# Weights converted to bfloat16 by GpSimd's DMAs, with the norm's weight moved into x

## The edit

GpSimd's queue issues DMAs that read float32 weights from HBM and write bfloat16 straight into the resident weights: all of w_in in 13 pieces, and the lower half of w_out (the attention rows) in two. The upper half of w_out, which needs the group norm's weight, still lands in float32 (three buffers) and is cast by VectorE alone. The norm's weight comes in as a table `nwb` of 128 x 1024 and is multiplied into x, together with the reciprocal root mean square, on VectorE. In the prologue VectorE also does the second half of the rotation, which GpSimd did; in the loop GpSimd keeps it. The sums of squares of x run one tile further ahead.

```diff
-        wslot = [st[0], st[1], st[2], st[3], xr[0], xr[1], xr[2], Pff, gates, ys]
+PIECES = [(C_QK, 512, c, 2) for c in (0, 2, 4, 6)] + [(c0, 512, c, 4) for c0 in (C_V, C_SQ) for c in (0, 4)]
+PIECES += [(C_SKV, 256, 0, 8)] + [(c0, 512, c, 4) for c0 in (C_RG, C_SG) for c in (0, 4)]
...
         # SyncE
-            def load_w(matrix, c0):
...
+            def load_wr(c):
+                if c >= 3:
+                    sp.wait_ge(v_cast, c - 2)
+                sp.dma_start(out=wr[c % 3][:, :], in_=wout_d[c * 128:(c + 1) * 128, :]).then_inc(dwr[c], 16)
...
         # TensorE, project, tile 0
-                        if k < half:
-                            pe.wait_ge(v_cast, casts_done(last) - half + k + 1)
-                        if k >= half:
-                            pe.wait_ge(g_cast, casts_done(last) - half + k - half + 1)
+                        for m, piece in enumerate(PIECES):
+                            if piece[0] == c0 and piece[2] == c:
+                                pe.wait_ge(dw[m], 16)
...
         # VectorE
-            def cast(n):
-                half = PIECES[n][4] // 2
-                dve.wait_ge(dw[piece_slot(n)], 16 * slot_turn(n))
-                for k in range(half):
-                    out, landed, scale = cast_operands(n, k)
-                    dve.tensor_scalar(out, landed, scale, None, ALU.mult, ALU.bypass).then_inc(v_cast, 1)
+            def cast_wr(c):
+                dve.wait_ge(dwr[c], 16)
+                dve.tensor_scalar(w_out_bf[:, c, :], wr[c % 3][:, :], par[:, P_RW + c:P_RW + c + 1], None, ALU.mult,
+                                  ALU.bypass).then_inc(v_cast, 1)
+
+            def norm_x(t):
+                dve.wait_ge(a_rs, t + 1)
+                if t == 0:
+                    dve.wait_ge(d_nwb, 16)
+                dve.scalar_tensor_tensor(xn[t % 2][:, :], xs[t % NXS][:, :], ss[t % 2][:, 2:3], nwb[:, :], ALU.mult,
+                                         ALU.mult).then_inc(v_xn, 1)
...
+            def rotate_early(f):
+                rotate(f)
+                dve.wait_ge(v_rot, f + 1)
+                a, b, o = halves(t1), halves(t2), halves(qkr[f % 5])
+                dve.tensor_tensor(o[:, :, 0, :], a[:, :, 0, :], b[:, :, 1, :], ALU.subtract).then_inc(v_qkr, 1)
+                dve.tensor_tensor(o[:, :, 1, :], a[:, :, 1, :], b[:, :, 0, :], ALU.add).then_inc(v_qkr, 1)
...
             for t in range(NT):
                 f = t + LEAD
                 if f < NT:
                     rotate(f)
-                if t == 0:
-                    cast(sg[0])
-                    cast(sg[1])
+                if f + 2 < NT:
+                    norm_x(f + 2)
                 mask_ret(t)
...
         # GpSimd
-            def cast(n):
-            def scale_x(t):
...
+            win = win_d.rearrange("(c p) n -> p c n", p=128)
+            for n, (c0, cols, first, chunks) in enumerate(PIECES):
+                pool.dma_start(out=w_in_bf[:, first:first + chunks, c0:c0 + cols],
+                               in_=win[:, first:first + chunks, c0:c0 + cols]).then_inc(dw[n], 16)
+            wout = wout_d.rearrange("(c p) n -> p c n", p=128)
+            for hf in range(2):
+                pool.dma_start(out=w_out_bf[:, 4:8, hf * 512:(hf + 1) * 512],
+                               in_=wout[:, 4:8, hf * 512:(hf + 1) * 512]).then_inc(dwo[hf], 16)
```

More of the change, by code:

```diff
@@ L30 @@
 NXT = 7
[L32 to L60, removed]
+P_RW, P_QW, P_KW, P_SK, P_RB, P_ID, P_MC, P_N = 0, 4, 68, 132, 140, 396, 524, 652
+PIECES = [(C_QK, 512, c, 2) for c in (0, 2, 4, 6)] + [(c0, 512, c, 4) for c0 in (C_V, C_SQ) for c in (0, 4)]
+PIECES += [(C_SKV, 256, 0, 8)] + [(c0, 512, c, 4) for c0 in (C_RG, C_SG) for c in (0, 4)]
 def _t5_bucket_np(n):
@@ L114, in build_nc @@
     rope_d = din("rope", [SEQ, 512])
+    nwb_d = din("nwb", [128, D_MODEL])
     out_d = nc.dram_tensor("out", [SEQ, D_MODEL], F32, kind="ExternalOutput").ap()
@@ L140, in build_nc @@
         EBp = sb("EBp", [128, 8, 128])
-        st = [sb(f"st{i}", [128, D_MODEL]) for i in range(4)]
+        wr = [sb(f"wr{i}", [128, D_MODEL]) for i in range(3)]
+        nwb = sb("nwb", [128, D_MODEL])
         xs = [sb(f"xs{i}", [128, D_MODEL]) for i in range(NXS)]
@@ L213, in build_nc @@
         drt = [sem(f"rope_in{i}") for i in range(4)]
-        dw = [sem(f"weights_in{i}") for i in range(10)]
+        dw = [sem(f"weights_in{i}") for i in range(len(PIECES))]
+        dwo = [sem(f"wout_swa_in{i}") for i in range(2)]
+        dwr = [sem(f"wout_ret_in{i}") for i in range(4)]
         d_xT = [sem(f"xT_in{i}") for i in range(2)]
@@ L219, in build_nc @@
         d_mTr, d_mTs = sems("mT_ret mT_swa")
-        d_par, d_ohb = sems("par_in ohb_in")
+        d_par, d_ohb, d_nwb = sems("par_in ohb_in nwb_in")
         d_out = [sem(f"out{i}") for i in range(2 * NXR)]
@@ L229, in build_nc @@
         (v_set, v_ident, v_oh, v_rb, v_rbm, v_xT, v_rot, v_redq, v_redk, v_qn, v_kn, v_sT, v_T, v_Tb, v_bn, v_ag, v_y, v_den,
-         v_rec, v_ms, v_ot, v_qkw, v_mt, v_kwq, v_ebc, v_ebp, v_cast) = sems(
+         v_rec, v_ms, v_ot, v_qkw, v_mt, v_kwq, v_ebc, v_ebp, v_cast, v_xn, v_qkr) = sems(
             "dve_set dve_ident dve_oh dve_rb dve_rbm dve_xT dve_rot dve_redq dve_redk dve_qn dve_kn dve_sT dve_T dve_Tb dve_bn "
-            "dve_ag dve_y dve_den dve_rec dve_ms dve_ot dve_qkw dve_mt dve_kwq dve_EBc dve_EBp dve_cast")
-        g_set, g_xn, g_qkr, g_p, g_mr, g_gs, g_cast = sems(
-            "pool_set pool_xn pool_qkr pool_P pool_mr pool_gs pool_cast")
+            "dve_ag dve_y dve_den dve_rec dve_ms dve_ot dve_qkw dve_mt dve_kwq dve_EBc dve_EBp dve_cast "
+            "dve_xn dve_qkr")
+        g_set, g_qkr, g_p, g_mr, g_gs = sems("pool_set pool_qkr pool_P pool_mr pool_gs")
         def rot_view(table):
@@ L259, in wait_qnT, with wait_xn, wait_qkr @@
                 engine.wait_ge(d_qnT[t % 2], 16 * ((t - LEAD) // 2 + 1))
[L261 to L267, removed]
+        def wait_xn(engine, t):
+            engine.wait_ge(v_xn, t + 1)
+        def wait_qkr(engine, f):
+            if f < LEAD:
+                engine.wait_ge(v_qkr, 2 * f + 2)
+            else:
+                engine.wait_ge(g_qkr, 2 * (f - LEAD) + 2)
         def sp_program(sp):
@@ L271, in load_x @@
                 if t >= NXS:
-                    sp.wait_ge(g_xn, t - NXS + 1)
+                    wait_xn(sp, t - NXS)
                 sp.dma_start(out=xs[t % NXS][:, :], in_=x_d[t * 128:(t + 1) * 128, :]).then_inc(dx[t % NXS], 16)
             def load_xr(t):
[L277 to L281, removed]
+                if t >= NXR:
                     sp.wait_ge(d_out[2 * (t % NXR)], 16 * (t // NXR))
@@ L307, in turn_x @@
             def turn_x(t):
-                sp.wait_ge(g_xn, t + 1)
+                wait_xn(sp, t)
                 if t >= NXT:
@@ L313, in turn_qk @@
             def turn_qk(f):
-                sp.wait_ge(g_qkr, 2 * f + 2)
+                wait_qkr(sp, f)
                 if f > LEAD:
@@ L340, in sp_program @@
             sp.dma_start(out=par[:, :], in_=par_d).then_inc(d_par, 16)
+            sp.dma_start(out=nwb[:, :], in_=nwb_d).then_inc(d_nwb, 16)
             load_x(1)
-            load_w(0, C_QK)
+            load_x(2)
             load_rot(0)
-            load_x(2)
-            load_rot(1)
             load_x(3)
[L347 to L351, removed]
+            for t in range(1, 4):
+                load_rot(t)
             load_x(4)
+            load_x(5)
             load_rot(4)
-            load_w(0, C_RG)
-            load_x(5)
-            load_w(0, C_SG)
             turn_x(LEAD + 1)
             load_x(6)
-            load_w(1, 0)
             load_xr(0)
+            for c in range(3):
+                load_wr(c)
             load_rot(5)
-            load_w(1, 512)
             for t in range(NT):
@@ L372, in sp_program @@
                     load_xr(t + 1)
+                if f + 2 < NT:
+                    turn_x(f + 2)
                 if f < NT:
                     turn_qk(f)
-                if f + 2 < NT:
-                    turn_x(f + 2)
                 if t > 0:
@@ L381, in sp_program @@
                     turn_qn(f)
+                if t == 0:
+                    load_wr(3)
                 if t > 0:
@@ L391, in transpose_x @@
             def transpose_x(t):
-                pe.wait_ge(g_xn, t + 1)
+                wait_xn(pe, t)
                 if t == 2 or t == 3:
@@ L405, in project @@
                     if t == 0:
-                        last = [m for m in pieces_of(0, c0) if PIECES[m][3] <= c][-1]
-                        half = PIECES[last][4] // 2
-                        k = c - PIECES[last][3]
-                        if k < half:
-                            pe.wait_ge(v_cast, casts_done(last) - half + k + 1)
-                        if k >= half:
-                            pe.wait_ge(g_cast, casts_done(last) - half + k - half + 1)
+                        for m, piece in enumerate(PIECES):
```

(118 more changed lines are left out.)

## What the kernel has to compute

```python
h = rms_norm(x, norm_w)
proj = einsum('bsd,de->bse', h, w_in)
rq, rk, rv, rg, sq, sk, sv, sg = split(proj)       # 256 256 512 512 512 128 128 512 columns
ro = retention(rotary(rq), rotary(rk), rv)          # 4 heads, chunks of 128
ro = group_norm(ro) * ret_norm_w * silu(rg)
so = sliding_window_attention(rms_norm(sq, q_norm_w), rms_norm(sk, k_norm_w), sv, sinks, rel_bias)
so = so * silu(sg)                                  # 8 heads, window 128
x = x + einsum('bse,ed->bsd', concatenate([ro, so]), w_out)
```

## Baseline

| | |
|---|---|
| time, median of 3 runs | 338.99 us (338.44 to 340.87) |
| profiled execution | 341.53 us, span of the slowest core 340.0 us (all cores 332.1 to 340.0) |
| TensorE matmul busy | 281.6 us (83%) |
| VectorE busy | 200.2 us (59%) |
| GpSimd busy | 185.2 us (54%) |
| ScalarE busy | 170.5 us (50%) |
| DMA | 56.61 MB, 167 GB/s on average |

### Profiler output for the unedited kernel

The page is one execution under the profiler, slowest core; times in us unless marked ns, Lnnn a source line. Parts: engine busy times, 40 slices in busy tenths (PEclk is TensorE's granted clock), DMA queues, the critical chain, the costliest instruction groups (busy, mean ns, idle before and its releaser), DMA issues.

```text
span 340.0 us, 7064 instructions; the slowest of 8 cores (332.1 to 340.0 us)
## 1 busy us (share of the span) xinstructions
PE 281.6 (83%) x1726; PEld 134.3 (39%) x1726; DVE 200.2 (59%) x589; ACT 170.5 (50%) x329; POOL 185.2 (54%) x202
## 2 busy tenths in 40 slices
PE   0765897595649999999999999999999796978655
PEld 0512445241215445444545453544545332324321
DVE  1632774766338485858577685948585552627341
ACT  3430155536335658575666666665655744343520
POOL 2436574184684757483847557575737546263620
PEclk9999999896969999999999999999999967679987
DMA  6999829578997766677847475765627324040231
GB/s 187 272 333 338 254 91 292 176 133 280 278 240 229 176 144 176 156 199 127 227 116 218 126 201 120 227 96 159 145 61 145 90 87 134 22 151 36 62 94 64
DMA packets 64103, 56.61 MB, mean 167 GB/s; under 512 B 45408, under 2 KB 46528, under 8 KB 64064
## 3 DMA queue, kind: packets, MB, share of 16 engines
q1 hardware_dynamic: 64064, 56.16, 61.6%
HBM read 37.14 MB, written 8.39 MB: 134 GB/s over the span
## 4 chain that ended last, share of the span: by engine, by line
PE 51%; DVE 18%; DMA 10%; issue 10%; ACT 4%; POOL 3%; SPq 2%; DVEq 1%; POOLq 0%; ACTq 0%
PE p_b L413 37%; PE p_b L586 8%; DMA s_st<-w_in 4%; DMA s_st<-w_out 4%; PE p_b L491 2%; DVE s_ys L894 2%; DVE s_bst L883 2%; DVE s_par L865 2%; DVE s_xr L924 2%; DVE s_ssq L826 2%; DMA s_xs<-x 2%; DVE s_qkn L836 2%; DVE s_mixed L917 1%; ACT s_xn L654 1%; PE p_b L518 1%
## 5 line engine op out<-in xcount | busy, mean ns | idle before, releaser
L413 PE MATMUL p_b<-s_w_in_bf,s_xT 128*128 128x512 bf16 (+1 forms) x768 | 183.5, 389 | 18.1 <-DVE s_t L813 6.5
L413 PEld LDWEIGHTS p_b<-s_w_in_bf,s_xT 128*128 128x128 bf16 x768 | 73.8, 103 | 99.8 <-issue 47.1
L586 PE MATMUL p_b<-s_w_out_bf,s_mT 128*128 128x512 bf16 x256 | 60.8, 392 | 3.7 <-DMA s_mT<-s_mixed 3.7
L1092 POOL TENSOR_TENSOR s_mixed<-s_ys,s_gates 128x512 bf16<-128x512 f32 x16 | 20.3, 1267 | 63.3 <-ACT s_gates L721 63.3
L735 ACT ACTIVATE s_Pff<-p_b,s_mtmp 128x512 f32<-128x512 f32 x62 | 40.9, 685 | 26.1 <-POOL s_Pbf L1083 26.0
L1083 POOL TENSOR_TENSOR s_Pbf<-s_Pff,s_EBc 128x512 bf16<-128x512 f32 x32 | 39.9, 1268 | 24.1 <-ACT s_Pff L735 24.1
L586 PEld LDWEIGHTS p_b<-s_w_out_bf,s_mT 128*128 128x128 bf16 x256 | 25.5, 100 | 36.4 <-issue 8.3
L1083 POOL TENSOR_TENSOR s_Pbf<-s_Pff,s_EBp 128x512 bf16<-128x512 f32 x30 | 37.5, 1272 | 0.0
L735 ACT ACT_TABLE_LOAD x15 | 19.2, 1283 | 33.8 <-PE p_b L491 33.8
L851 DVE TENSOR_TENSOR s_sT<-p_b,s_par 128x256 bf16<-128x256 f32 x32 | 12.1, 419 | 40.5 <-PE p_b L518 40.5
L1061 POOL TENSOR_SCALAR s_xn<-s_xs,s_ss 128x1024 bf16<-128x1024 f32 x16 | 18.9, 1182 | 21.4 <-ACT s_ss L662 21.4
(11 more groups left out here) (93 smaller groups left out, 337.2 us busy)
## 6 DMA issues: line engine op xcount, KB each, us to landing
s_xs<-x SPq DMA_DIRECT2D x16, 512.0 KB, 5.2
s_xr<-x SPq DMA_DIRECT2D x16, 512.0 KB, 5.4
out<-s_xr SPq DMA_DIRECT2D x32, 256.0 KB, 2.3
s_st<-w_in SPq DMA_DIRECT2D x14, 512.0 KB, 9.6
s_rt<-rope SPq DMA_DIRECT2D x16, 256.0 KB, 5.3
s_st<-w_out SPq DMA_DIRECT2D x6, 512.0 KB, 12.5
s_xr<-w_in SPq DMA_DIRECT2D x5, 512.0 KB, 15.5
s_xr<-w_out SPq DMA_DIRECT2D x2, 512.0 KB, 11.2
```

The lines of the kernel that those rows point to most:

```text
L413: ins = pe.matmul(out[:, 0:n], xT[t % NXT][:, c, :], w_in_bf[:, c, c0:c0 + n], start=c == 0, stop=c == 7)
L586: ins = pe.matmul(B_O[hf][:, :], mT[t % 2][:, c, :], w_out_bf[:, c, hf * 512:(hf + 1) * 512], start=c == 0, stop=c == 7)
L1092: pool.tensor_tensor(mixed[:, 0:512], ybuf, gate_r, ALU.mult).then_inc(g_mr, 1)
```

## Timing with the edit

Slower: a run takes 2.5% more time than it did.

The changed kernel takes 348.37 us (median of four) where the kernel before takes 339.22 us in the same comparison: a ratio of 1.0249, 95% interval 1.0189 to 1.031. In some executions of either kernel the cores of one die show a lower granted clock and the time is some per cent longer (377.0 us among the four here); ratios and intervals are of the others. The profiled execution took 346.01 us, with a span of 344.5 us on its slowest core.

A forecast was written before the change was run, and what follows sets the result against it. The prediction took TensorE to bound the middle of the kernel, with waits for weights in the first 110 us. Its sum was 339 - 23 (front) + 1 (VectorE pass) = 317 us, range 304 to 334.

The forecast's parts named there:

- the front: First 110 us, prologue and first two loop steps: weights flow without waiting for VectorE or GpSimd casts, 23 us saved.
- the 1 us put down for the new VectorE pass: In the loop, ahead of the mask: about 1.3 us of VectorE work per tile adds perhaps 1 us in all.
- the full middle stretch: From 110 to 260 us: TensorE is busy 147.63 us of 150, so the change cannot move it much.
- step 1 of the loop is over at 87 us: End of the loop's first two steps: now about 110 us, put at 87, 23 us saved.
- a start of 8: Front: by TensorE's work alone, some 75 us plus this start, step 1 could be over at 83 us.
- the data bound: Front: some 23 MB must land, taking 71 us at 323 GB/s or 97 us at 238 GB/s.
- the added VectorE pass: In the loop, about 1.3 us per tile where VectorE idles 1.2 us per instruction; TensorE hardly sees it.
- The way to the other side: Front: GpSimd's converting DMAs at half of 238 GB/s, weights taking 115 us, kernel 350 us; chance of slower 0.07.

## Looking back

### Why the prediction was wrong

**What was forecast, and the main cause of what came.** The forecast was 317 us, from a front (the first 110 us: prologue and two steps of the loop) 23 us shorter; the kernel takes 348.37 us, 2.5% more than before. That it is slower comes from the loop: ScalarE sums the squares of x one tile further ahead, while SyncE loads x no earlier, so each step waits for a load issued in that same step. The step, from one tile's output projection to the next, grew from 15.78 to 17.25 us on the slowest cores, 11.8 us over eight steps, and on all eight cores from at most 15.81 to at least 16.16. With x loaded one tile earlier and nothing else changed, the step was 15.79 us and the kernel took 339.69 us; with the sums ahead put alone into the kernel before, the step was 17.62 us. (That kernel took 355.57 us, part of it in one longer step in which it sums two tiles.) That it is not faster comes from the front, the larger part of the miss. Counted in spans, 340 before, the forecast was 318 us: the front gave 1.0 us in place of 23, which adds 22, the loop added 11.8, the end gave back 6.3, and the 1 us put down for the new VectorE pass did not show. That makes the 344.5 us measured.

**That the change cannot move the full middle stretch much: wrong.** TensorE was busy 147.6 of 150 us from 110 to 260 us, and that was taken to mean that the stretch was safe. A full engine says that nothing waits long now; it does not say how much slack the chains beside it have. That the sums of squares run one tile further ahead stood in the description of the change, and the forecast priced it at nothing, without a reason. To price it takes two places: the step in which SyncE issues the load of that tile, and the time from issue to landing (5.2 us by the median before). The load of tile t+7 is issued at the head of step t; before, it was needed in step t+1, and now in step t. ScalarE's waits for x from 110 to 255 us went from none to 17.1 us:

```profile
ACT s_xn L614 <- DMA s_xs<-x: 17.1, 7, 3.2
```

**That step 1 of the loop is over at 87 us: wrong.** Its last work, the first output projection, ended at 108.3 us (104.72 plus 3.62), against 109.3 before. The forecast had taken a value between two bounds, TensorE's work of 75 us behind a start of 8, and some 23 MB at the rate of the DMA engines. Of the two, the data bound was the better: in the first 66 us the changed kernel's DMA engines are full (their share, next to last, is 1.09; before it stand the busy us of PE, PEld, DVE, ACT and POOL and the clock, behind it GB/s):

```profile
0.00:66.00 66.00, 42.58 (x337) 24.05 (x337) 32.55 (x75) 24.84 (x59) 13.35 (x27) 0.95 1.09 188
```

188 GB/s are 12.4 MB as written; with the 6.8 MB of GpSimd's converting DMAs read at twice their size, 19.2 MB or some 290 GB/s. By this rate the 23 MB cannot all land before some 80 us. What failed was the start of 8 us, and to put TensorE's work behind it as if it could then run while its data came in any order. The first columns of w_in were whole at 27.2 us, 8.7 us later than before, and from there to the first output projection TensorE was busy for 60.2 of 77.4 us; the chain of waits passes x of tile 7, which landed at 79.9 us, and the last float32 piece of w_out, at 95.8 us. Why the first columns came later no run isolates: with nine pieces of w_in in place of thirteen they were whole at 28.0 us, so the last four of the thirteen are not it. With x of tiles 6 and 7 and the float32 pieces of w_out issued earlier, these only made w_in later, and the first output projection stayed at 105.4 us. With half of most columns of w_in left out besides, 4.7 MB or a fifth of the front's data, it came at 96.5 us, and the kernel took 330.28 us. So the rate of the data holds the front, and a fifth of the data is worth 9 us of it, where the rate alone would make it 17. With that fifth left out, the 68.5 us behind the first columns hold no further wait for a transfer; how they divide among the engines is open.

The Trainium skill (DMA: Bandwidth & Descriptors, section "Rules for kernel authors") says that spreading DMAs over several issuing engines does not help bandwidth, because all run on the same 16 DMA engines and interleave. The traces agree: with x and w_out issued earlier on SyncE, the median time from issue to landing of GpSimd's pieces of w_in went from 31.6 to 39.2 us.

**That the added VectorE pass, which scales x, hardly shows on TensorE: right.** It takes 1.28 us per tile (1.3 forecast), and with x loaded earlier the step with the pass in it is 15.79 us, as long as without.

**The way to the other side: the outcome was slower, but not by that way.** Named was a converting DMA at half the rate, with weights landing until 115 us, step 1 over at about 120 and the kernel at 350 us. The last piece of w_in was issued at 11.9 us and landed at most 49.3 us later, 61.2 us in, and GpSimd's half of w_out by 67.4 us; everything together was read at some 290 GB/s, so the weights did not move at half of 238. That the time came near 350 us is luck: it came from the loop.

### What to carry to other kernels

When a change moves an operation to an earlier tile, look up in which step its input is issued and how long it takes to land; an engine that works in order passes that wait on to everything behind it, and through its results to the next issue, so that a single late load can set the period of the loop. A full engine in the profile is no protection: read the slack of the chains beside it. And where transfers fill the front of a kernel, as here, lifting the wait on one load can move it to another: issuing x and w_out earlier left the first output projection where it was (105.4 us), and only fewer bytes moved it. Other orders of the loads were not tried.

### What the runs showed of the hardware that was not expected

VectorE's new pass slows GpSimd beside it. GpSimd multiplies scores by the exponentials of the bias (128x512 float32, L1026 after), in pairs. The mean of one product with the table EBc, which stands beside the pass, was 1268 ns before, 1446 ns after, 1509 ns with x loaded one tile earlier, and 1266 ns when the scaling was back on GpSimd; the products with the other table, EBp, stayed at 1268 ns. One trace of the changed kernel shows both cases. A pair that begins right behind the pass takes 2.50 us, a pair during which the pass runs 3.40 us (GpSimd's timeline, then VectorE's):

```profile
167.55 2.50 POOL L1026 TENSOR_TENSOR s_Pbf<-s_Pff,s_EBc 128x512 bf16<-128x512 f32 x2 [3.02 <-ACT s_Pff L695]
...
184.02 3.40 POOL L1026 TENSOR_TENSOR s_Pbf<-s_Pff,s_EBc 128x512 bf16<-128x512 f32 x2 [1.94 <-ACT s_Pff L695]
```

```profile
166.24 1.28 DVE L764 SCALAR_TENSOR_TENSOR s_xn<-s_xs,s_ss,s_nwb 128x1024 bf16<-128x1024 f32 x1
...
183.79 1.28 DVE L764 SCALAR_TENSOR_TENSOR s_xn<-s_xs,s_ss,s_nwb 128x1024 bf16<-128x1024 f32 x1
```

The Trainium skill (SBUF — State Buffer, section "Who interferes with whom") says that a VectorE instruction with two inputs in SBUF contends with a GpSimd instruction that reads SBUF. The numbers agree, as the pass reads x and the weight's table; here it cost the step nothing.

From 260 to 340 us the mean granted clock, between the levels of 2.4 and 1.2 GHz, was 0.82 of full speed in the kernel before, after TensorE had been busy 147.6 of 150 us, and 0.94 in the changed kernel, after 139.8 of 150 us; the rows before and after (busy us of PE, PEld, DVE, ACT and POOL; clock, DMA share, GB/s):

```profile
260.00:340.00 80.00, 58.92 (x320) 25.56 (x317) 38.07 (x131) 31.17 (x50) 33.99 (x33) 0.82 0.29 83
```

```profile
260.00:340.00 80.00, 62.19 (x388) 28.62 (x387) 43.09 (x146) 38.09 (x59) 40.74 (x40) 0.94 0.33 93
```

With x loaded one tile earlier TensorE was busy for 147.8 of the 150 us again, and from 260 us to the end of that run, at 336 us, the clock was 0.88. From tile 9 to the end the changed kernel won back 6.3 of its 11.8 us. No run isolates the cause, or whether the clock alone won that back.
